# Dealing the wide matmuls of a quarter of a scan turn: most in the first burst, where they were dealt evenly

### What is the reference?

```python
h = modulate(x, norm_mix_g, sh1, sc1);  proj = h @ w_in
# RWKV-7, per token and head (S is 64 x 64)
S = S * w_t - (S @ kk_t) (a_t * kk_t)^T + v_t k_t^T ;  o_t = S r_t
y_a = attend(q, k, v)                                # keys of 9 chunks of 64
x = x + g1 * ((gate_r * (y_r @ w_br_r) + gate_a * (y_a @ w_br_a)) @ w_out)
x = x + g2 * (square(relu(h2 @ w_ff1)) @ w_ff2)
```

### Which lines change?

A quarter's matmuls were dealt in proportion to the steps done in it. Now, beyond the first `BURST_AT` steps of the quarter (one matmul for each step until then), as many are done as leave one for each step still to come.

```diff
 QUARTERS = (14, 26, 34, 50)
 OWN_QUARTERS = (18, 30, 38, 62)
+BURST_AT = (8, 0, 0, 0)
...
-            beside.products(pe, block, -(-PASSES * at // (quarters[quarter] - first)))
+            beside.products(pe, block, at if at <= BURST_AT[quarter] else PASSES - quarters[quarter] + steps_done[0])
```

### What does the profiler show before the change?

The page is one execution under the profiler, slowest core; times in us unless marked ns, Lnnn a source line. Parts: engine busy times, 40 slices in busy tenths (PEclk is TensorE's granted clock), DMA queues, the critical chain, the costliest instruction groups (busy, mean ns, idle before and its releaser), DMA issues. The chain is left out here.

```text
span 1452.6 us, 41646 instructions; the slowest of 8 cores (1427.3 to 1452.6 us)
## 1 busy us (share of the span) xinstructions
PE 1290.8 (89%) x18561; PEld 1155.7 (80%) x18561; DVE 729.6 (50%) x1626; ACT 488.2 (34%) x1062; POOL 322.4 (22%) x295
## 2 busy tenths in 40 slices
PE   4699999899999999999999989895536795999997
PEld 0698999888888888888888887785524695999996
DVE  1573634455555444454454344553337664666554
ACT  1753621133233323332332222321115633544433
POOL 2000001143244424343353223140103100000001
PEclk8799999999999999999999999997757897999998
DMA  9551241122122212222222145332073434566550
GB/s 289 154 174 73 80 122 42 47 68 60 52 74 63 74 34 68 64 56 63 63 76 65 56 124 138 97 100 31 9 240 105 138 106 116 160 165 166 163 161 33
DMA packets 203262, 144.16 MB, mean 99 GB/s; under 512 B 14038, under 2 KB 193604, under 8 KB 202060
## 3 DMA queue, kind: packets, MB, share of 16 engines
q1 hardware_dynamic: 159484, 109.36, 26.4%
q10 hardware_dynamic: 43600, 32.14, 7.3%
HBM read 119.14 MB, written 22.35 MB: 97 GB/s over the span
## 5 line engine op out<-in xcount | busy, mean ns | idle before, releaser
L763 PE MATMUL wkv_front<-h_hi_late,w_hi 128*128 128x400 f32 (+1 forms) x328 | 123.7, 377 | 0.0
L740 POOL TENSOR_TENSOR w_lo<-w_raw,w_hi 128x1024 fp32r<-128x1024 f32 x33 | 79.2, 2401 | 131.3 <-ACT w_hi L735 131.3
L763 PE MATMUL wkv_front<-h_lo_late,w_hi 128*128 128x400 f32 (+1 forms) x328 | 106.7, 325 | 0.0
L763 PE MATMUL wkv_front<-h_hi_late,w_lo 128*128 128x400 f32 (+1 forms) x328 | 106.6, 325 | 0.0
L2293 DVE TENSOR_TENSOR ff_lo<-ff_raw,ff_hi 128x1024 fp32r<-128x1024 f32 x64 | 78.5, 1226 | 41.9 <-ACT ff_hi L2242 41.9
L2003 PE MATMUL ff_ps<-h_hi,ff_hi 128*128 128x288 f32 x256 | 78.3, 306 | 13.3 <-DVE h_lo L2309 13.3
L2242 ACT ACTIVATE ff_hi<-ff_raw 128x1024 fp32r<-128x1024 f32 x64 | 67.5, 1054 | 55.7 <-PE ff_ps L2003 49.5
L1198 PE MATMUL wkv_x<-wkv_sum,wkv_power 64*64 64x64 f32 x2112 | 80.2, 222 | 3.2 <-issue 2.3
L1198 PEld LDWEIGHTS wkv_x<-wkv_sum,wkv_power 64*64 64x64 f32 x2112 | 69.6, 136 | 13.9 <-issue 11.2
L2003 PE MATMUL proj_ps<-h_hi_late,h_hi_early 128*128 128x400 f32 (+1 forms) x216 | 78.3, 363 | 0.0
L2003 PE MATMUL proj_ps<-h_lo_late,h_hi_early 128*128 128x400 f32 (+1 forms) x216 | 77.9, 361 | 0.0
(11 more groups left out here) (348 smaller groups left out, 3396.0 us busy)
## 6 DMA issues: line engine op xcount, KB each, us to landing
ff_raw<-in_w_ff SPq DMA_DIRECT2D x64, 512.0 KB, 4.8
w_raw<-in_w_in ACTq DMA_DIRECT2D x30, 512.0 KB, 4.1
w_raw<-in_w_ada SPq DMA_DIRECT2D x22, 512.0 KB, 5.2
ada_w<-in_w_ada SPq DMA_DIRECT2D x8, 1024.0 KB, 14.3
x_rows<-in_x_window SPq DMA_DIRECT2D x16, 512.0 KB, 3.6
rows_mixed<-keep_proj SPq DMA_DIRECT2D x14, 576.0 KB, 4.5
w_raw<-in_w_in SPq DMA_DIRECT2D x12, 512.0 KB, 6.0
proj_mixed<-in_w_ada SPq DMA_DIRECT2D x10, 512.0 KB, 5.5
```

What stands on the lines that cost most here:

```text
L740: pool.tensor_tensor(self.lo[:, n % 2], self.raw[:, n % 2], self.hi[:, n % 2].bitcast(F32), ALU.subtract).then_inc(self.lo_made, 1)
L763: mm = pe.matmul(self.bank(g)[:, 0:w], weights[:, n % 2, kk, :], h[:, kk, :], start=(kk == 0 and j == 0), stop=last)
```

### What were the times without the change?

| what | value |
|---|---|
| time, median of 3 | 1446.48 us (1445.35 to 1448.06) |
| profiled execution, its own time | 1454.53 us |
| span of its slowest core (core 2) | 1452.6 us |
| spans of the eight cores | 1427.3 to 1452.6 us |
| PE busy in the span | 1290.8 us (89%) |
| PE busy, 400 to 800 us, per 100 us | 98.2, 98.6, 99.1, 97.9 |
| PE busy, 800 to 1000 us, per 100 us | 92.9, 84.1 |
| DVE, ACT, POOL busy | 729.6, 488.2, 322.4 us |
| modulation tiles (512 KB), median to landing | 5.2 us (two of the ring), 5.5 us (third) |

### What was predicted before the run?

The prediction took TensorE's own order as the limit in the scan, with no matmul added or removed. 1446.5 + 6 (ring) + 0 to 2 (state wait), less a little for sooner loads, gave 1451 us, range 1443 to 1457.

### Did it help?

The kernel now needs 0.84% more time.

The changed kernel takes 1457.63 us (median of 6 runs, 1456.07 to 1467.92) against 1445.91 us before: ratio 1.0084, 95% interval 1.0056 to 1.0112. It is slower by 0.8%, some 12 us. The profiled execution took 1467.92 us, the longest of the six, its slowest core (core 6) 1465.9 us.

What follows compares the result with a forecast made beforehand.

Steps and rivals of the forecast that it cites:

- The direction: Whole kernel: slower given chance 0.50, within 0.2% 0.28, faster 0.22.
- the sum: Whole kernel: 1446.5 + 6 + 0 to 2, less a little for loads landing sooner: 1451 us.
- Nothing is lost there: Third quarter of lean turns: two wide matmuls after a level cover its eviction; nothing lost, nothing gained.
- The state wait: After a turn's first chunk, 6.2 us in 14 turns: about 2 us of cover lost, perhaps as much given back.
- The ring's third tile: Third quarter, turns 14 to 16: burst waits 2.1 us a turn for the third weight tile, about 6 us.
- The way to a faster kernel: VectorE and GpSimd finish the next front early, 6.2 us of state waits go, ring loads land in time: 1441 us.

### Why was the prediction wrong?

The forecast was 1451 us, range 1443 to 1457. The direction was right, and so was one step of the sum; another failed, and with it the size. The main cause of the measured 12 us is the burst in the third quarter: with that quarter alone dealt evenly again, and the bursts elsewhere kept, the kernel took 1444.42 us, as before the change (ratio 0.9988, 0.9968 to 1.0008).

- **"Nothing is lost there": wrong, some 8 us.** The prediction held that two wide matmuls after a level of the third quarter, where there were six, still cover the level's eviction. It looked at one of the quarter's four levels, the second, saw that two are as long as its eviction, and applied that to all four. It left out what stands between the second level's eviction and the fourth's (wkv_QT) in VectorE's order: three products of the next turn's front. They take 2.0 us at least, 2.9 in a turn before the change and 3.6 in the same turn after it, beside GpSimd. Six wide matmuls after each level had hidden them; two did not. PE's wait for wkv_QT rose from 1.0 to 7.7 us in turns 2 to 12. With the third quarter even for the modulation alone, so that only the projection blocks still burst there, the kernel took 1452.36 us, 7.9 us above that with all of them even. That two wide matmuls would have covered the eviction without this queue shows in the run with the three products moved up, ahead of the second level's eviction: the wait for wkv_QT was gone, with two wide matmuls still, and one of 12.5 us stood at the second level's eviction, which the products now preceded.
- **The state wait: the sum had the wrong sign.** This is PE's wait for the state after a turn's first chunk. The sum charged 0 to 2 us: 2 us of cover lost, and perhaps as much given back by a later start. The wait fell by 4.5 us (6.2 to 1.7 in turns 2 to 12), which hid part of the loss above: those turns grew by 3.6 us only.
- **The clock: not foreseen.** In turn 1 the wait of 1.5 us was followed by some 3 us at half the granted clock (0.50) on all eight cores. Of the 2.0 us by which that turn grew, 0.5 is the longer wait, and most of the rest is this (an estimate: half of 3 us). In the run with the products moved up, where that wait was gone, the turn took 45.1 us, against 47.9. The wait does not settle it alone: turn 2 stood as long in one place and kept its clock at 1.00.
- **The ring's third tile: right in the sum, in part by luck.** The prediction had 2.1 us in each of three turns, 6 us. The waits for it came to 5.8 us on the mean (0.4 before), and dealing the modulation evenly in the third quarter took back 5.3 us of time. But the turns had 1.1, 1.5 and 3.2 us, and the 3.2 is some 7 us on three cores, where the load took some 10 us, and 0.7 to 1.6 on the others; the prediction had one load time of 5.5 us throughout.
- **The sum.** 1446.5 plus 6 gave 1451 with something taken off. The ring alone makes about 1451; the 7.9 us of the projection blocks were missing, and 1457.63 lies just above the range.
- **The way to a faster kernel.** It had VectorE and GpSimd finish the front during the burst, and 1441 us. The state waits did shrink, but VectorE could not finish early, since the three products come behind an eviction that itself waits for the burst to end. When they were moved ahead of it, GpSimd's own pass in that time stretched them (one to 2.83 us), and the kernel took 1467.62 us.

With the third quarter even, the bursts of the other quarters save 3.4 us in turns 2 to 12, and the time hardly shows it. On the mean of the cores, about half is lost again in turn 13 (47.3 us, 45.4 before): in its fourth quarter the burst of the modulation runs into its second weight tile, and the waits for such a tile come to 1.75 us in that turn (0.3 before). Where the rest goes is left open; from turn 13 on the cores differ by several us, too much to tell.

### What carries over to other kernels?

Filler between dependent levels is there to cover the slowest eviction, and that is set by the queue of the evicting engine, not by the eviction's own time (here 0.9 us, with 2.9 to 3.6 us ahead of it in the queue): before dealing filler unevenly, read what else stands in that queue between two evictions, and how long those instructions take beside their neighbours. A burst ahead of the levels gives the other engines idle time only for what is already in front of them in their order. And where a buffer is used again in a ring, a burst shortens the time that its load has by the filler it pulls forward; read the slowest load in that place, on every core, not the median.

### What did the hardware show that was not expected?

VectorE's products with both operands in SBUF stretch beside GpSimd: kk_a took 0.69 us alone, up to 1.66 after the change, and, with the products moved up, 2.83 beside a GpSimd pass of 2.39. The product kk of the same size, with one operand in PSUM, took 0.68 us (0.675 to 0.680) in all 16 turns of core 2. The Trainium skill, "SBUF — State Buffer", section "SBUF: two separate sides", says that a GpSimd instruction that reads SBUF and a VectorE instruction with two SBUF inputs take a shared pair of ports one at a time, the later one waiting for the whole of the other; the trace agrees, 2.83 us being 0.69 and most of 2.39.

TensorE's clock fell to half within dense work, 0.5 to 1.8 us after a wait of 1.5 us had ended in turn 1, and stayed there for about 3 us, on all eight cores. After waits of 1.0 us in the same place, before the change and with the third quarter even, it fell on none. But the wait goes with the fall without deciding it: after a wait of 1.5 us in turn 2 it did not fall, and in the run with the third quarter even for the modulation alone, whose turns 1 to 12 are dealt as with the change and had the same two waits, it fell in turn 1 on six cores, in turn 2 on one, and in neither on one.
